# Last expert round added to the residual by a 0/1 product, and one fetched row added by identity products

**Trace summary.** The page is one execution under the profiler, slowest core; times in us unless marked ns, Lnnn a source line. Parts: engine busy times, 40 slices in busy tenths (PEclk is TensorE's granted clock), DMA queues, the critical chain, the costliest instruction groups (busy, mean ns, idle before and its releaser), DMA issues.

```text
span 1371.0 us, 20293 instructions
## 1 busy us (share of the span) xinstructions
PE 1178.8 (86%) x7544; PEld 661.7 (48%) x7544; DVE 705.8 (51%) x1651; ACT 280.5 (20%) x700; POOL 107.3 (8%) x167
## 2 busy tenths in 40 slices
PE   5999999889987888897869999998899689799681
PEld 2555544554552544554424554555445455356350
DVE  3355877785376232232362677877744743233124
ACT  1210043661121000000022013347311110000000
POOL 2000000001002110111000000000010011112100
PEclk9999999999988998999989999999999679899896
DMA  9421101248459999999960211014482599999996
GB/s 374 165 78 50 62 31 39 95 170 317 174 193 413 414 419 420 419 419 420 408 261 10 88 60 62 1 62 193 186 322 86 207 410 417 419 419 418 419 395 247
DMA packets 59762, 334.58 MB, mean 244 GB/s; under 512 B 10672, under 2 KB 10672, under 8 KB 27404
## 3 DMA queue, kind: packets, MB, share of 16 engines
q1 hardware_dynamic: 43776, 290.54, 52.3%
q0 software_dynamic: 14448, 37.50, 7.2%
q10 hardware_dynamic: 1440, 5.24, 1.0%
HBM read 320.31 MB, written 25.51 MB: 252 GB/s over the span
## 4 chain that ended last, share of the span: by engine, by line
PE 50%; DMA 17%; SPq 13%; DVE 8%; issue 5%; ACT 3%; DVEq 2%; PEld 1%; POOL 0%; ACTq 0%; PEldq 0%; POOLq 0%
PE bank L1802 13%; SPq L392 11%; PE bank L2101 10%; PE bank L1733 9%; DMA ring<-in_stream 9%; DMA U<-in_stream 5%; PE bank L2223 4%; PE bank L2256 3%; PE bank L1677 2%; SPq L390 2%; DMA U<-moe_out 1%; DVE U L1293 1%; PE bank L1890 1%; PE bank L1916 1%; SPq L429 1%
## 5 line engine op out<-in xcount | busy, mean ns | idle before, releaser
L1802 PE MATMUL bank<-HT,ring 128*128 128x512 f32 (+1 forms) x640 | 175.4, 435 | 2.0 <-issue 2.0
L2223 PE MATMUL bank<-ring,HT 128*32 128x256 f32 (+2 forms) x800 | 146.5, 433 | 34.5 <-DMA U<-in_stream 23.7
L2223 PE MATMUL bank<-U,HT 128*32 128x256 f32 (+2 forms) x992 | 153.0, 416 | 18.2 <-DMA ring<-in_stream 10.8
L1733 PE MATMUL bank<-ring,HT 128*128 128x512 f32 x320 | 147.3, 602 | 2.9 <-ACT HT L664 1.4
L1802 PEld LDWEIGHTS bank<-HT,ring 128*128 128x128 f32 x640 | 97.3, 191 | 79.7 <-issue 79.7
L2223 PEld LDWEIGHTS bank<-U,HT 128*32 128x32 f32 (+2 forms) x992 | 88.0, 137 | 57.3 <-issue 39.0
L1136 DVE SCALAR_TENSOR_TENSOR U<-U,prm 128x655 f32<-128x655 f32 x120 | 107.9, 899 | 7.8 <-issue 0.6
L2223 PEld LDWEIGHTS bank<-ring,HT 128*32 128x32 f32 (+2 forms) x800 | 80.1, 142 | 61.6 <-issue 46.7
L2101 PE MATMUL bank<-ring,HT 128*128 128x512 f32 x240 | 106.3, 592 | 0.0
L894 ACT ACTIVATE HT<-bank 128x256 f32<-128x256 f32 x32 | 12.3, 384 | 417.0 <-PE bank L2223 417.0
L1593 DVE TENSOR_TENSOR HT<-bank,HT 128x256 f32<-128x256 f32 x32 | 13.6, 425 | 161.7 <-ACT HT L894 161.7
(11 more groups left out here) (390 smaller groups left out, 1691.0 us busy)
## 6 DMA issues: line engine op xcount, KB each, us to landing
ring<-in_stream SPq DMA_DIRECT2D x142, 1024.0 KB, 13.4
U<-in_stream SPq DMA_DIRECT2D x72, 1024.0 KB, 25.2
spare<-in_stream SPq DMA_DIRECT2D x24, 1024.0 KB, 25.6
RAB<-in_stream SPq DMA_DIRECT2D x14, 1024.0 KB, 24.4
U<-in_stream SPq DMA_DIRECT2D x14, 512.0 KB, 19.3
CAT<-in_stream SPq DMA_DIRECT2D x14, 512.0 KB, 21.6
RAB<-mod_rows POOLq DMA_DIRECT2D x12, 512.0 KB, 7.5
moe_in<-CAT POOLq DMA_DIRECT2D x10, 512.0 KB, 3.4
```

The lines of the kernel that those rows point to most:

```text
L1733: ins = e.matmul(bank[:], HT[:, k, t * P:(t + 1) * P], wide(q, k), start=(k == 0), stop=(k == KD - 1))
L1802: ins = e.matmul(out, wt(q)[:, k, P * (n % 2):P * (n % 2) + P], HT[:, k, lo:lo + w], start=(k == 0), stop=(k == KD - 1))
L2223: ins = e.matmul(PS[2 + p][s, FF * j:FF * j + FF], xgT[:, p, k, s], w, start=(k == 0), stop=(k == KD - 1))
```

**Starting point.**

- time, median of 3 runs: 1370.3 us (1366.48 to 1371.94)
- span of the profiled execution (its own time): 1371.0 us
- busy TensorE, share of the span: 86%
- busy VectorE: 51%
- busy ScalarE: 20%
- busy GpSimd: 8%
- HBM read, written: 320.31 MB, 25.51 MB
- chain that ended last: TensorE, DMA, SyncE's queue, VectorE: 50%, 17%, 13%, 8%

**Computes.**

```python
def run(args):                                   # one block of up to 128 rows, one expert
    xb, e = args
    return (jax.nn.silu(xb @ wg[e]) * (xb @ wu[e])) @ wd[e]
...
    return jnp.einsum('nk,nkd->nd', w, ys[slot]) # two weighted expert rows for each token

def trunk_layer(x, cond, lp, ctx_k=None, ctx_v=None, ctx_state=None, rope=None):
    ...
    x = x + g1 * mix
    x = x + g2 * hierarchical_moe(rms_norm(x, lp['norm2']) * (1 + sc2) + sh2, lp)
    return x, k, v, st
```

**Modification.** Round 15 is no longer scattered. VectorE builds a 0/1 matrix `picks` for each token tile, and TensorE multiplies it by round 15's weighted rows, so that each token's row of that round stands in PSUM; for token tiles 1 to 4 TensorE adds the fetched row `yk[1]` there by a product with the identity. VectorE adds the PSUM banks to `X`, and then `yk[0]` (for tile 0 also `yk[1]`). Each layer has its own `moe_out`, and both are filled with zeros near the beginning. TensorE does `down(14)` ahead of `up(15, 1)`, and the weight tiles are loaded in that order. The `keep_active` products at the layer boundary and in the last rounds are taken out, and the reads of the overflow count stand earlier.

```diff
@@ tiles_used
-    for r in range(1, NR):
+    for r in range(1, NR - 1):
         out += [(r, 0), (r, 1), (r - 1, 2)]
+    out += [(NR - 1, 0), (NR - 2, 2), (NR - 1, 1)]
@@ names
+        zeros = spare[:, 0, 0:D]
+        picks = spare[:, 0, 0:NTOK].rearrange("p (t n) -> p t n", t=NT)
+        tokno, pickat = spare[:, 0, D:D + P], spare[:, 0, D + P:D + P + NT]
...
+        def last_bank(t, h):
+            return PS[(6, 2, 4, 6, 2)[t] + h]
+        def rows_sent(l, p):
+            return 16 * ((NR // 2 - p) * (l + 1))
@@ SyncE
                     load_q(q)
+                    if l == 0 and q == base(0) + 5:
+                        e.wait_ge(S["cst"], 25)
+                        for m in range(DEPTH):
+                            e.dma_start(yk_drams[m].rearrange("(t p) d -> p t d", p=P), zeros.unsqueeze(1).to_broadcast((P, 2 * NT, D))
+                                        ).then_inc(S["out_st"], 16)
...
                 for i in range(2):
-                    e.wait_ge(yfree[i], 16 * (NR // 2) * (l + 1))
+                    e.wait_ge(yfree[i], rows_sent(l, i))
@@ GpSimd
-                for r in range(NR):
+                for r in range(NR - 1):
                     if r + 4 < NR:
                         gather(r + 4)
                     scatter(r)
+                    if r == NR - 4:
+                        e.wait_ge(free[RING], spare_done(l))
+                        e.iota(tokno, [[1, P]], base=2048, channel_multiplier=0, allow_small_or_imprecise_dtypes=True).then_inc(S["pool_rdy"], 1)
@@ VectorE
                 if l:
+                    last_rows(0, l - 1)
                     rows_back(0, l - 1)
...
                     norm1(0, 1)
                     scaled(0)
+                    last_rows(1, l - 1)
+                    evac1(0)
+                    last_rows(2, l - 1)
                     rows_back(1, l - 1)
-                    evac1(0)
                     rows_back(2, l - 1)
+                    last_rows(3, l - 1)
                     rows_back(3, l - 1)
                     norm1(1, 2)
                     scaled(1)
                     scaled(2)
+                    last_rows(4, l - 1)
                     evac1(1)
                     evac1(2)
                     rows_back(4, l - 1)
...
+                def last_picks():
+                    n, shape = blocks[NR - 1][0], (P, NT, P)
+                    e.wait_ge(S["pool_rdy"], 3 * (l + 1))
+                    e.tensor_scalar(pickat, rowhi[:, 0:NT], -1.0, sf[:, n:n + 1], ALU.mult, ALU.add); dr()
+                    e.tensor_tensor(picks, tokno.unsqueeze(1).to_broadcast(shape), pickat.unsqueeze(2).to_broadcast(shape), ALU.is_equal)
...
                         gated(r + 1)
                     if r + 2 < NR:
                         rows_in(r + 2)
+                    if r == NR - 2:
+                        last_picks()
+                        some = e.value_load(ovn[0:1, 0:1], min_val=0, max_val=NOVF)
                     result(r)
...
+                def last_rows(t, m):
+                    e.wait_ge(S["last_ps"], NT * m + t + 1)
+                    for h in range(2):
+                        k = slice(512 * h, 512 * h + 512)
+                        ins = e.tensor_tensor(X[:, t, k], last_bank(t, h)[:], X[:, t, k], ALU.add)
+                    ins.then_inc(S["last_sb"], 1)
+                    dr()
+
                 def rows_back(t, m):
                     e.wait_ge(rows_at[t], 16 + 32 * (m + 1))
-                    e.tensor_tensor(X[:, t, :], X[:, t, :], yk[0][:, t, :], ALU.add); dr()
-                    e.tensor_tensor(X[:, t, :], X[:, t, :], yk[1][:, t, :], ALU.add).then_inc(S["x_rdy"], 1)
+                    if t == 0:
+                        e.tensor_tensor(X[:, t, :], X[:, t, :], yk[1][:, t, :], ALU.add); dr()
+                    e.tensor_tensor(X[:, t, :], X[:, t, :], yk[0][:, t, :], ALU.add).then_inc(S["x_rdy"], 1)
@@ TensorE
+            def last_round(l, t):
+                if t >= 3:
+                    e.wait_ge(S["last_sb"], NT * l + t - 2)
+                for h in range(2):
+                    ins = e.matmul(last_bank(t, h)[:], picks[:, t, :], yb[:, 1, 512 * h:512 * h + 512], start=True, stop=(t == 0))
+                if t:
+                    e.wait_ge(rows_at[t], 16 + 32 * (l + 1))
+                    for h in range(2):
+                        ins = e.matmul(last_bank(t, h)[:], ident[:], yk[1][:, t, 512 * h:512 * h + 512], start=False, stop=True)
+                ins.then_inc(S["last_ps"], 1)
...
                 if l:
-                    e.wait_ge(rows_at[0], 16 + 32 * l)
-                    keep_active(20)
                     normed_tile(l, 0)
-                    keep_active(6)
+                    last_round(l - 1, 3)
+                    e.wait_ge(S["last_sb"], NT * (l - 1) + 3)
                     qkv_tile(0)
+                    last_round(l - 1, 4)
+                    e.wait_ge(S["last_sb"], NT * l)
                     normed_tile(l, 1)
                     normed_tile(l, 2)
...
                     turn(r)
+                    if r == NR - 2:
+                        down(r)
                     if r + 1 < NR:
                         up(r + 1, 1)
                     if r + 2 < NR:
                         rows_in(r + 2)
-                    if r == NR - 2:
-                        keep_active(9)
-                    down(r)
+                    if r != NR - 2:
+                        down(r)
...
+                e.wait_ge(S["y2_sb"], NR * (l + 1))
+                for t in range(3 if l + 1 < DEPTH else NT):
+                    last_round(l, t)
```

More of the change, by code:

```diff
@@ L154, in build @@
         h2_dram = nc.dram_tensor("moe_in", (NTOK, D), F32, kind="Internal").ap()
-        yk_dram = nc.dram_tensor("moe_out", (2 * NTOK, D), F32, kind="Internal").ap()
+        yk_drams = [nc.dram_tensor(f"moe_out{l}", (2 * NTOK, D), F32, kind="Internal").ap() for l in range(DEPTH)]
         X = sb("X", [P, NT, D])
@@ L285, in build @@
         split_at = (nrow2, CAT[:, 4, :])
-        names = ("ld_rope ld_par ld_g1 ld_rows ld_g2 ld_modc cst bar silu_c mod_ps mod_st ld_cond ld_modb fill_ps fill_sb parts_ps parts_sb u_free x_rdy x_added sq_rdy xn_ready xT_ps hT_a hT_d "
-                 "pj_ps pj_sb dt_pe dt_act z_rdy ch_ps ch_sb ch_a pads conv_rdy convs_rdy xt_ps xt_sb uconv qk_rdy qkT_ps qkT_sb "
+        names = ("ld_rope ld_par ld_gates ld_rows ld_modc cst bar silu_c mod_ps mod_st ld_cond ld_modb fill_ps fill_sb parts_ps parts_sb x_rdy x_added sq_rdy xn_ready xT_ps hT_a hT_d "
+                 "pj_ps pj_sb dt_pe dt_act z_rdy ch_ps ch_sb ch_a pool_rdy conv_rdy convs_rdy xt_ps xt_sb uconv qk_rdy qkT_ps qkT_sb "
                  "att_s att_m att_den att_f att_fs att_exp att_pt ptc_a ptc_d att_pv att_o kv_st dt_dve cum_ps "
@@ L292, in build @@
                  "chosen soft_y m_rdy rank_ps slot_ps "
-                 "xgT_ps xgT_sb gu_ps sgate_rdy hh_rdy hhT_ps hhT_sb y2_ps y2_sb wslot_ps tables_rdy out_st")
+                 "xgT_ps xgT_sb gu_ps sgate_rdy hh_rdy hhT_ps hhT_sb y2_ps y2_sb tables_rdy out_st "
+                 "last_ps last_sb")
         S = {n: sem(n) for n in names.split()}
@@ L345, in cnd, with spare_done @@
             return 0 if t == 0 else 1
+        def last_bank(t, h):
+            return PS[(6, 2, 4, 6, 2)[t] + h]
+        def spare_done(l):
+            return 1 + max(spot[(l,) + tile][1] for tile in tiles_used() if slot_of((l,) + tile) == RING)
+        def rows_sent(l, p):
+            return 16 * ((NR // 2 - p) * (l + 1))
         def out_bank(n):
@@ L433, in _ @@
                     load_q(q)
+                    if l == 0 and q == base(0) + 5:
[3 more added lines that the diff above has]
+                                        ).then_inc(S["out_st"], 16)
+                if l:
+                    e.wait_ge(S["last_ps"], NT * l)
+                else:
+                    e.wait_ge(S["out_st"], 16 * DEPTH)
                 for i in range(SPARE):
                     load_expert(i)
-                e.wait_ge(S["u_free"], l + 1)
+                e.wait_ge(S["pool_rdy"], 3 * l + 2)
                 for i in range(SPARE, EXT):
@@ L448, in _ @@
                 load_expert(SPLIT)
-                e.wait_ge(S["slot_ps"], 2 * (l + 1))
+                e.wait_ge(S["slot_ps"], 3 * l + 2)
                 for i in range(SPLIT + 1, PLACES - 1):
@@ L460, in _ @@
                 some = e.value_load(ovn[0:1, 0:1], min_val=0, max_val=NOVF)
-                for slot in range(SPLIT, PLACES - 1):
-                    e.wait_ge(free[slot], 1 + max(spot[(l,) + t][1] for t in tiles if slot_of((l,) + t) == slot))
                 with e.If(some > 0):
+                    for slot in range(SPLIT, PLACES - 1):
+                        e.wait_ge(free[slot], 1 + max(spot[(l,) + t][1] for t in tiles if slot_of((l,) + t) == slot))
                     with e.Fori(0, NOVF) as i:
@@ L473, in _ @@
                     e.wait_ge(S[f"ov_scatter{l}"], 16 * NOVF)
+                for slot in range(RING + SPARE, RING + EXT):
```

(83 more changed lines are left out.)

**After the run.** The edit cost 0.78% of the run time.

The changed kernel takes 1383.4 us (1379.96 to 1385.52, 5 runs) where the kernel before takes 1371.21 us (1366.48 to 1375.74, 5 runs). The ratio is 1.0078, with a 95% interval of 1.0057 to 1.0098: slower by 12 us, and outside the forecast range of 1363.5 to 1376.

The account below looks back on a forecast made before the run. The prediction took each layer's end as bound by the last scatter, readback and adds in series. A 1.6 us gain at the end and 1.4 us loss at the boundary summed to -0.2 us: 1370 us, range 1363.5 to 1376.

Parts of the forecast that it names:

- the price and the place of the products: Last tile at the end: two identity products and a PSUM add, about 2.4 us, replace one 1.23 us add.
- At the end: End of layer 1: readback 2.9 us earlier, 1.2 us given back by the last tile, so 1.6 us gained.
- At the layer boundary: Between the layers: first readback 2 us earlier, but longer VectorE adds and waiting transposes, about 1.4 us later in all.
- 0.5 us of longer adds: At the layer boundary: VectorE does three PSUM pairs of 1.4 us each in place of three 1.23 us adds.
- 2.15 us of waits: At the layer boundary: tile 1's transposes wait for tile 2's scaling (0.75 us) and tile 4's PSUM pair (1.4 us).
- round 14's result is held on VectorE: Layer 1's last rounds: round 14's result waits behind round 15's gating, 0/1 matrix, gates and weightings, ending at 1342 us.
- the strongest way to be slower: Without fill products TensorE's clock stays low, delaying the boundary and doubling the end's identity products: 1377 us; slower given 0.12.
- the zeros cost no time that can be seen: The 10.5 MB of zeros falls where TensorE is busy on loaded weights; nothing counted.

**Why the prediction was wrong.**

The main cause of the slowdown is TensorE's time for the new f32 products. With both their operands read as bf16, and all else as in the change, the kernel took 1370.45 us, a ratio to the kernel before of 0.9992 (0.9972 to 1.0011), against 1383.4 us and 1.0078 for the change as it stands.

- **The step that failed: the price and the place of the products.** The forecast put the products and the PSUM add at 2.4 us in place of a 1.23 us add, and paid that once, for the last tile; it charged the boundary nothing for products. An f32 product of 128 by 512 takes 0.86 us at the full clock, so the last tile's two identity products and its PSUM add of 1.29 us are 3.0 us. The profile before had the size: TensorE's projection of two token tiles, 16 such products, took 14.00 us in 32 records (8 products per tile stand in the code). The Trainium skill, "FP8 and Floating Point Precision", section "TensorE Precision Notes", says that true FP32 takes four passes through the array; the runs agree, at 0.86 us for f32 and 0.225 us for bf16 (a pair in 0.45 us).
- **At the end**, the four products of a tile (3.44 us) became longer than VectorE's work on it (2.6 us), so all tiles from the second on went at TensorE's pace. From the issue of the readback to the end of the execution the kernel took 22.30 us before, 27.19 after, and 22.74 with bf16 operands. The end was to gain 1.6 us and lost 3.1. With bf16 operands it gained 1.6 (41.97 us from round 14's transposes, against 43.55 before the change), but that this is the forecast's number is partly luck: the readback came 2.0 us sooner and not 2.9, and the time from the last add to the end of the execution fell from 3.9 to 3.0 us, which the forecast did not have.
- **At the layer boundary**, the forecast followed VectorE's order and expected +1.4 us. TensorE's order decided: 15.3 us of products between 700.45 and 723.5 us of the profile after, ahead of the first tile's transposes and again between its projection and the second tile's. It cost 8.5 us, of which 3.4 went when fill products kept the clock up ahead of these products. The first readback was to come 2 us sooner; from round 14's transposes it was issued 0.5 us sooner (21.56 us in place of 22.07). The forecast's own terms there, 0.5 us of longer adds and 2.15 us of waits less the 2 us, make +0.7 and not +1.4; with the measured 0.5 us they make +2.2, and with bf16 operands the boundary cost 2.3 (49.05 against 46.74). So VectorE's part of the account fits what was measured once the products were short.
- **Right: round 14's result is held on VectorE.** The forecast said that it would stand behind round 15's gating, the 0/1 matrix (estimated at 1.2 us; 0.22 and 0.82 us of instructions) and 1.28 + 1.41 us of gates and weighting. The profile shows just this. The result was forecast to end at 1342 and ended at 1342.4, if the profile after is set back by the 7.53 us by which its round 14 transposes start later; the readback was issued 1.8 us sooner, where 2.9 was forecast. What the forecast did not weigh is what the reordering itself costs: with the old order and its nine fill products put back alone the last readback was issued another 2.8 us sooner, and the kernel took 1378.87 us, a ratio of 1.0061 (1.0037 to 1.0086, which still overlaps that of the change).
- **Partly right: the strongest way to be slower.** It named the clock: low at the boundary, delaying the first projection and what follows, and doubling the products at the end, 1377 us. The 0.57 that it read stood there with the fill products in place, so the profile before did not show what they gave. The boundary part happened, two pairs of products at a granted clock of 0.50 to 0.74 taking 6.7 us in place of 3.44. The end part did not: the clock was 1.00 there. Fill products against it gave only 1380.66 us, a ratio of 1.0066. The named delay came true mostly at full clock, by the products' own length: with the clock kept up by these fill products the boundary still lost 5.1 of the 8.5 us.
- **Right: the zeros cost no time that can be seen.** Between 34 and 68 us TensorE was busy 33.17 us in both profiles, while the data moved rose from 170 to 419 GB/s.

The late result and the low clock are not small beside the products. With the old order and fill products at the boundary put in together, and the f32 products kept, the kernel took 1375.99 us (ratio 1.0030, 1.0013 to 1.0047), so about three fifths of the loss went, and at the boundary the first two pairs still ran below the full clock. These shares overlap with that of the products, which were longer by the low clock and started later by the late readback. How far each adds to the other was not separated further. Nor was the old order run together with bf16 operands, which would show what the change gains without either loss.

**What to carry to other kernels.**

Price a product on TensorE by rows of the same shape and type, and count the records that one product leaves: here two, so the mean of one record is half the price. Then place it in the engine's own program order and ask what stands behind it; a product that waits for a late DMA holds back ready work of the next stage. Work moved from a busy engine to an idle one at a hand-over can pay only if the new engine's time per tile is no longer than that of the old: here it was 3.44 us on TensorE against 2.6 on VectorE.

**What the runs showed of the hardware.**

The 0/1 products of 128 by 512 with both operands read as bf16 at a stride of two elements (the upper half of each f32 word) ran at 0.225 us each, 3.8 times as fast as the f32 products at 0.86 us. After 3.84 us of idle time TensorE began the last down product at half speed (records 0.85 us apart, later 0.43; the granted clock between 1350 and 1356 us was 0.57), so that it took 5.9 us; with 16 fill products in that wait it took 3.7.
